# An encoder layer on eight cores: attention scores in three sets of two banks, and the work around them reordered

### Which function is being tuned?

```python
h = rms_norm(x, norm_mix)
q, k, v, zg, qm, gate_logits = split(h @ w_in)      # 1024 | 256 | 256 | 1024 | 512 | 3*2048
q = rope(rms_norm(q per head, q_norm))              # 8 query heads of 128
k = rope(rms_norm(k per head, k_norm))              # 2 key heads
y_attn = softmax(q k^T / sqrt(128)) v @ w_attn_o
u, vv = split(gelu(zg)); vv = rms_norm(vv, sgu_norm)
y_gmlp = (u * (w_spatial @ vv + b)) @ w_gmlp_o      # in chunks of 128 tokens
mem_n = rms_norm(mem, mem_norm)
km, vm = split(mem_n @ w_mem_kv)                    # 4 heads
y_mem = softmax(rms_norm(qm) rms_norm(km)^T / sqrt(128)) vm @ w_mem_o
x = x + (sigmoid(g_a)*y_attn + sigmoid(g_g)*y_gmlp + sigmoid(g_m)*y_mem) @ w_out
h2 = rms_norm(x, norm_ffn)
x = x + square(relu(h2 @ w_ffn_up)) @ w_ffn_down    # 8192 wide
```

### What does the change do?

- Attention: groups of two banks (`GS`), three sets of them (`NB`). The first group's scores are issued ahead of the last but one transpose of the queries, with the query banks permuted so that the banks are free.
- Memory tokens: their mean squares come from a token-major copy (`memN`) on VectorE, the gain is applied without the scale, both inside the attention; the scale (`mem_rs`) is applied after the projection. `mem_stat`, 16 matmuls on TensorE, is gone.
- The roots of the memory branch and the gMLP norm are powers of -0.5 on GpSimd in place of square root (ScalarE) and reciprocal (VectorE). Projections of memory tokens are issued earlier.
- FFN: the squares of the plain block go from VectorE to ScalarE; `b_sum` and `b_dif` are split and reordered; the `a_sums` of the next block of pairs come three residual additions later (five of the last eight in place of two stand before it).
- The output is stored in 17 pieces in place of 4, the last one 512 columns of one chunk.

```diff
-    QB = [0, 2, 6]
+    QB = [2, 6, 0]
-    GS, NB = 3, 2
+    GS, NB = 2, 3
@@ q_mm / q_tr
-            if tt >= 1:
+            if 1 <= tt < 7:
                 q_tr(tt - 1)
@@ scores(g)
-                w.wait_ge(sg("q_scl"), 8)
-                w.wait_ge(sg("q_cp"), 7)
+                w.wait_ge(sg("q_scl"), 7)
+                w.wait_ge(sg("q_cp"), 4 if GS * (g + 1) <= 4 else 7)
@@
-        for g in range(NB):
+        scores(0)
+        q_tr(6)
+        for g in range(1, NB):
             scores(g)
@@ TensorE, after the attention
+        mem_proj(0, 0)
         p3_tr(6)
-        mem_stat()
         zu(4)
+        mem_proj(1, 0)
         p3_tr(7)
         zu(5)
-        mem_proj(0, 0)
+        k_mem_tr(0)
+        mem_proj(0, 1)
         zu(6)
-        mem_proj(1, 0)
+        k_mem_tr(1)
+        mem_proj(1, 1)
         zu(7)
@@ ScalarE
-        def nh_root(n):
-            w.wait_ge(sg("nh_ss"), n + 1)
-            ev(m_sd, m_ss, AF.Sqrt, scale=1.0 / 128.0, bias=eps_col).then_inc(sg("nh_sd"), 1)
@@ GpSimd
+        def nh_power(n):
+            w.wait_ge(sg("nh_ss"), n + 1)
+            w.wait_ge(sg("nh_out"), n)
+            pool.tensor_scalar(out=m_ss, in0=m_ss, scalar1=128.0 * EPS, scalar2=None, op0=ALU.add).then_inc(sg("p_eps"), 1)
+            w.wait_ge(sg("p_eps"), n + 2)
+            pool.tensor_tensor(out=m_rs, in0=m_ss, in1=m_half, op=ALU.pow).then_inc(sg("nh_rs"), 1)
@@ VectorE, in the attention's loop over units
+            if u == 12:
+                mem_squares(0)
+            if u == 13:
+                mem_squares(1)
+                mem_root()
+            if u == 14:
+                mem_gain(0)
+            if u == 15:
+                mem_gain(1)
@@ VectorE, FFN
-                if c == 12 and p < NPR:
-                    a_sums(p)
+                    if (c, t) == (14, 0) and p < NPR:
+                        a_sums(p)
@@ stores
-        for cg in range(4):
-            w.wait_ge(sg("xdown"), 96 + 8 * (cg + 1))
-            sp.dma_start(out=outT[:, 4 * cg:4 * cg + 4, :], in_=xres[:, 4 * cg:4 * cg + 4, :]).then_inc(sg(f"d_out{cg}"), 16)
+        for c in range(15):
+            w.wait_ge(sg("xdown"), 96 + 2 * (c + 1))
+            sp.dma_start(out=outT[:, c, :], in_=xres[:, c, :]).then_inc(sg("d_out"), 16)
+        for t in range(2):
+            w.wait_ge(sg("xdown"), 127 + t)
+            sp.dma_start(out=outT[:, 15, t * 512:(t + 1) * 512], in_=xres[:, 15, t * 512:(t + 1) * 512]).then_inc(sg("d_out"), 16)
```

More of the change, by code:

```diff
@@ L70, in build @@
     memT_d = din("memT", [128, 16, 256])
+    memN_d = din("memN", [2, 128, 2048])
     wmkv_d = din("wmkv", [128, 16, 1024])
@@ L203, in build @@
     wmkv = B(44, [16, 1024], BF16)
-    memT = B(76, [16, 256], F32)
+    memN, memN_sq = B(124, [2048], F32), B(132, [2048], F32)
+    memT = B(124, [8, 256], F32)
     uT = B(92, [4, 1024], F32)
[L206 to L210, removed]
+    memn = B(132, [16, 256], BF16)
+    mem_ss, mem_rs = small[:, 4:6], small[:, 6:8]
+    mem_ms, m_half = small[:, 8:10], small[:, 12:16]
+    m_sq, m_qn = B(76, [512], F32), B(78, [512], F32)
+    m_ss, m_rs = B(80, [4], F32), B(80.5, [4], F32)
+    qmn = [B(81, [512], BF16), B(82, [512], BF16)]
     gt1 = [B(196, [512], F32), B(200, [512], F32)]
     gt2 = [B(198, [512], F32), B(202, [512], F32)]
-    mrs, mrs2 = B(204, [256], F32), B(205, [256], F32)
     vg = [B(76 + 2 * i, [512], F32) for i in range(8)]
@@ L441, in values @@
             for j in (3, 0, 1, 2):
+                if u == 0 and mine[0][1] == 0:
+                    w.wait_ge(sg("q_scl"), 8)
                 if mine[0][1] == 0:
@@ L450, in values @@
             return m
-        for g in range(NB):
+        scores(0)
+        q_tr(6)
+        for g in range(1, NB):
             scores(g)
-        w.wait_ge(sg("const"), 5)
+        w.wait_ge(sg("const"), 6)
         ahead = NB
@@ L465, in tensor_program @@
                 m = values(g, u)
-            if g == (NS - 33) // GS:
-                m.then_inc(sg("v_half"), 1)
         def p3_mm(tt):
@@ L502, in zu @@
             m.then_inc(sg("zu_mm"), 1)
[L504 to L509, removed]
         def mem_proj(mt, half):
@@ L515, in mem_proj @@
             w.wait_ge(sg("d_wmkv"), 32)
-            w.wait_ge(sg("mem_sd"), 1)
-            w.wait_ge(sg("nh_ps"), 8)
+            if half == 1:
+                w.wait_ge(sg("nh_ps"), 7 + mt)
             for c in range(16):
@@ L757, in up_pair @@
             w.wait_ge(sg("b_sum"), 8)
+            w.wait_ge(sg("h2"), 32)
             w.wait_ge(sg("c22"), p - 1)
@@ L765, in up_pair @@
             product(bb, wt[:, 8:16, c2], h2T[:, 8:16, lo], False)
+            w.wait_ge(sg("b_dif"), 16)
             w.wait_ge(sg("f_u"), p + 1)
@@ L769, in up_pair @@
             w.wait_ge(sg("c21"), p + 1)
+            w.wait_ge(sg("b_sum"), 24)
             product(bb, wt[:, 8:16, c1], b_sum[1], False)
@@ L937, in nh_sq @@
                 w.wait_ge(sg("mem_proj"), n - 7)
+                w.wait_ge(sg("mem_rs"), 1)
             w.wait_ge(sg("nh_ss"), n)
-            ev(m_sq, bank(b), AF.Square).then_inc(sg("nh_sq"), 1)
-        def nh_root(n):
-            w.wait_ge(sg("nh_ss"), n + 1)
-            ev(m_sd, m_ss, AF.Sqrt, scale=1.0 / 128.0, bias=eps_col).then_inc(sg("nh_sd"), 1)
+            if n < 8:
+                ev(m_sq, bank(b), AF.Square).then_inc(sg("nh_sq"), 1)
+            else:
+                ev(m_sq, bank(b), AF.Square, scale=mem_rs[:, n - 8:n - 7]).then_inc(sg("nh_sq"), 1)
         def gelu_in(gi):
@@ L955, in gelu_sig @@
             ev(gt2[gi % 2], gt1[gi % 2], AF.Sigmoid, scale=C2).then_inc(sg("gelu_sig"), 1)
[L957 to L961, removed]
         gelu_in(0)
@@ L965, in scalar_program @@
         nh_sq(0, 6)
-        nh_root(0)
         nh_sq(1, 7)
-        nh_root(1)
         for i in range(1, 4):
@@ L971, in scalar_program @@
                 nh_sq(tt, 6 + tt % 2)
-                nh_root(tt)
             gelu_in(i)
             gelu_sig(i)
[L975 to L980, removed]
+        nh_sq(8, KMB[0])
         gelu_in(4)
         gelu_sig(4)
+        nh_sq(9, KMB[1])
         gelu_in(5)
         gelu_sig(5)
-        nh_sq(8, KMB[0])
-        nh_root(8)
+        w.wait_ge(sg("mem_proj"), 3)
+        ev(vm[:, 0], bank(VMB[0]), AF.Copy, scale=mem_rs[:, 0:1]).then_inc(sg("vm_cp"), 1)
         gelu_in(6)
         gelu_sig(6)
-        nh_sq(9, KMB[1])
-        nh_root(9)
+        w.wait_ge(sg("mem_proj"), 4)
+        ev(vm[:, 1], bank(VMB[1]), AF.Copy, scale=mem_rs[:, 1:2]).then_inc(sg("vm_cp"), 1)
         gelu_in(7)
         gelu_sig(7)
-        for mt in range(2):
-            w.wait_ge(sg("mem_proj"), 3 + mt)
-            ev(vm[:, mt], bank(VMB[mt]), AF.Copy).then_inc(sg("vm_cp"), 1)
         def m_exp(u):
             w.wait_ge(sg("m_scores"), u + 1)
-            ev(pm_[u], bank(MSB[u % 2], 2).rearrange("p (a b) -> p a b", b=512), AF.Exp, scale=SCALE).then_inc(sg("m_exp"), 1)
+            ev(pm_[u], bank(MSB[u % 2], 2).rearrange("p (a b) -> p a b", b=512), AF.Exp, scale=SCALE * 128.0).then_inc(sg("m_exp"), 1)
         def zv_sq(tt):
@@ L1005, in zv_sq @@
             ev(vsq, vg[tt], AF.Square).then_inc(sg("v_sq"), 1)
-        def zv_root(lo, hi):
-            w.wait_ge(sg("v_ss"), hi)
-            ev(vsd[:, lo:hi], vss[:, lo:hi], AF.Sqrt, scale=1.0 / 512.0, bias=eps_col).then_inc(sg("v_sd"), 1)
         def zv_gelu(tt):
@@ L1034, in scalar_program @@
         zv_sq(4)
-        zv_root(0, 4)
         zv_gelu(7)
@@ L1048, in scalar_program @@
         zv_sq(7)
-        zv_root(4, 8)
         for it in range(32):
@@ L1073, in scalar_program @@
                 ev(rsq[a % 2], bank(4 + jj % 2), AF.Relu).then_inc(sg("relu"), 1)
+                w.wait_ge(sg("relu"), a + 1)
+                if a == 0:
+                    w.wait_ge(sg("out_mm"), 32)
+                ev(hid[:, jj, t * 512:(t + 1) * 512], rsq[a % 2], AF.Square).then_inc(sg("hid"), 1)
         def square_to_hid(p, k, of):
@@ L1119, in vector_program @@
         dve.memset(w32m, 1.0 / 32.0).then_inc(sg("const"), 1)
+        dve.memset(m_half, -0.5).then_inc(sg("const"), 1)
         dve.memset(V[:, :, 128:129], 1.0).then_inc(sg("const"), 1)
@@ L1264, in vector_program @@
                 q_sum(tt + 1)
+            if tt == 7:
+                q_copy(6)
             q_rope(tt)
-            if tt >= 1:
+            if 1 <= tt < 7:
                 q_copy(tt - 1)
@@ L1295, in out_norm, with mem_squares, mem_root, mem_gain @@
                 bc(o_rec[u % 2].unsqueeze(2), [128, 4, 128]), ALU.mult).then_inc(sg("o_done"), 1)
+        def mem_squares(mt):
+            w.wait_ge(sg("d_mem"), 16 * (mt + 1))
+            own()
+            tt_(memN_sq, memN, memN, ALU.mult).then_inc(sg("mem_sq"), 1)
+            w.wait_ge(sg("mem_sq"), mt + 1)
+            dve.reduce_sum(out=mem_ss[:, mt:mt + 1], in_=memN_sq, axis=AX.X).then_inc(step.up(), 1)
+        def mem_root():
+            own()
```

(94 more changed lines are left out.)

### What did one profiled run look like?

One profiled execution on the slowest core, in us unless ns is written; L12 is line 12 of the kernel. 1 busy time (PEld: TensorE's weight loads), 2 busy tenths in 40 slices (PEclk: granted clock), 3 DMA queues, 4 the chain that ended last, 5 costly groups with the idle time before them and its releaser, 6 DMA issues.

```text
span 2450.3 us, 36044 instructions; the slowest of 8 cores (2438.0 to 2450.3 us)
## 1 busy us (share of the span) xinstructions
PE 2330.0 (95%) x14460; PEld 1189.7 (49%) x14460; DVE 833.0 (34%) x1368; ACT 974.2 (40%) x1165; POOL 51.9 (2%) x101
## 2 busy tenths in 40 slices
PE   5999998999999978799999999999989989999998
PEld 2444445777777633344444444444434434444443
DVE  2666573111100153522222221573244225323521
ACT  3666548999999835211111111222014003201400
POOL 1000000000000000000000000000000000000000
PEclk8999998999999989899999999999999999999999
DMA  9999605000010321355444456344534435343444
GB/s 187 176 186 184 117 5 119 28 27 27 18 24 14 70 35 35 56 90 84 81 69 69 82 109 153 69 69 70 86 70 86 72 66 103 70 77 73 91 103 137
DMA packets 27570, 201.53 MB, mean 82 GB/s; under 512 B 2960, under 2 KB 3216, under 8 KB 15120
## 3 DMA queue, kind: packets, MB, share of 16 engines
q0 software_dynamic: 13968, 153.26, 36.7%
q1 hardware_dynamic: 13440, 45.97, 5.9%
HBM read 344.09 MB, written 8.39 MB: 144 GB/s over the span
## 4 chain that ended last, share of the span: by engine, by line
PE 70%; ACT 19%; DVE 4%; DMA 3%; issue 3%; POOL 0%; DVEq 0%; ACTq 0%; POOLq 0%
PE psum L303 54%; ACT arena L810 18%; PE psum L752 15%; DVE arena L1110 2%; DMA arena<-wup 2%; DMA arena<-xT_all 1%; PE psum L329 1%; PE psum L306 1%; ACT L810 1%; PE psum L445 0%; DVE arena L1343 0%; DVE arena L1531 0%; DVE arena L1354 0%; DVE arena L1423 0%; DVE arena L1536 0%
## 5 line engine op out<-in xcount | busy, mean ns | idle before, releaser
L303 PE MATMUL psum<-arena 128*128 128x512 bf16 (+2 forms) x7844 | 1748.9, 377 | 90.6 <-DVE arena L1110 29.2
L303 PEld LDWEIGHTS psum<-arena 128*128 128x128 bf16 (+1 forms) x7844 | 745.1, 100 | 918.6 <-issue 142.2
L810 ACT ACTIVATE arena<-psum 128x1536 bf16<-128x1536 f32 (+4 forms) x568 | 600.3, 1181 | 1015.4 <-PE psum L752 515.6
L1110 DVE TENSOR_TENSOR arena<-arena,psum 128x512 f32<-128x512 f32 x392 | 269.1, 687 | 904.5 <-PE psum L303 730.7
L752 PE MATMUL psum<-arena 128*128 128x512 bf16 x1680 | 363.4, 379 | 5.4 <-DVE arena L1110 5.4
L810 ACT ACTIVATE arena<-arena 128x512 bf16<-128x512 f32 (+5 forms) x360 | 271.9, 766 | 242.6 <-DVE arena L1110 149.9
L1110 DVE TENSOR_TENSOR arena<-arena 128x512 f32<-128x512 f32 (+8 forms) x548 | 339.6, 659 | 59.3 <-DMA arena<-wup 24.2
L445 PEld LDWEIGHTS psum<-arena 128*128 128x128 bf16 x4096 | 260.5, 97 | 82.2 <-issue 1.9
L445 PE MATMUL psum<-arena 128*128 128x129 bf16 x4096 | 289.4, 219 | 0.3 <-ACT arena L810 0.3
L752 PEld LDWEIGHTS psum<-arena 128*128 128x128 bf16 x1680 | 164.2, 98 | 204.1 <-issue 6.3
L1282 DVE COPY arena<-psum 128x129 f32<-128x129 f32 x16 | 4.7, 292 | 393.3 <-PE psum L445 393.3
(11 more groups left out here) (45 smaller groups left out, 186.3 us busy)
## 6 DMA issues: line engine op xcount, KB each, us to landing
arena<-wp POOLq DMA_DIRECT2D x16, 2048.0 KB, 15.9
arena<-wup POOLq DMA_DIRECT2D x16, 2048.0 KB, 15.1
arena<-wdn POOLq DMA_DIRECT2D x16, 2048.0 KB, 15.3
arena<-xT_all POOLq DMA_DIRECT2D x30, 1024.0 KB, 13.0
arena<-wq SPq DMA_DIRECT2D x16, 512.0 KB, 14.2
arena<-xT_own SPq DMA_DIRECT2D x16, 512.0 KB, 3.5
arena<-wout POOLq DMA_DIRECT2D x4, 2048.0 KB, 17.8
arena<-xT_own SPq DMA_DIRECT2D x8, 1024.0 KB, 16.2
```

Of the source, the lines that this page charges most:

```text
L303: return pe.matmul(out, lhsT=lhsT, rhs=rhs, start=start, stop=stop)
L810: return act.activation(out=out, in_=in_, func=func, **kw)
L1110: return dve.tensor_tensor(out=out, in0=in0, in1=in1, op=op)
```

### How long did it take before?

| | |
|---|---|
| median of 3 runs | 2451.75 us (2449.76 to 2585.27) |
| profiled execution | 2452.11 us |
| its span, the slowest core | 2450.3 us (cores 2438.0 to 2450.3) |
| mean granted TensorE clock of that core | 0.981 |
| TensorE matmul busy | 2330.0 us (95%) |
| ScalarE busy | 974.2 us (40%) |
| VectorE busy | 833.0 us (34%) |
| attention, 376 to 843 us: TensorE / ScalarE busy | 461.62 / 461.50 of 467 us |

### What did the forecast say?

The prediction gave each of five places its own bound, with ScalarE busy 461.5 of 467 us in the attention and TensorE as full. Its terms, 10 - 8 - 16 - 17 - 3 - 3 = -37, gave 2415 us, range 2392 to 2442.

### Did it help?

The kernel now needs 2.4% less time.

The changed kernel takes 2392.14 us (median of 4 runs, 2391.79 to 2392.88); the kernel before took 2451.09 us beside it (median of 3). The ratio is 0.9761, with a 95% interval of 0.9742 to 0.9780: 59.0 us less, 2.4%. On every core the span is now 2385.2 to 2391.3 us.

A forecast was written before the change was run, and what follows sets the result against it.

The forecast's parts named there:

- Block boundaries: FFN: at each of three block boundaries TensorE waited about 6 us for late sums of weights; three more blocks ahead cover that, -17.
- Memory branch: Memory branch: 12.6 us of table loads and 6.3 us of memory normalisation go, GpSimd's powers take some back, -16.
- Attention: Attention: ScalarE has no gaps, 512 x 0.915 = 468 us replace 459; a third set of banks can't win back the +10.
- Start of the attention: Ahead of the first exponential: ScalarE idled 8.25 us for scores behind the last transposes; with scores first, -8.
- The reordered sums at the FFN's start: Start of the FFN: reordering the sums there gains 3 us, -3.
- the smaller last store: End of the kernel: last store, issued at 2443.75 of 2450.3 us, is now an eighth as large, -3.
- The strongest rival: Attention: exponentials of 1,024 columns don't overlap, 1.02 us each, +64 in place of +10, about 2469 us; slower had 0.04.

### Why was the prediction right in its direction and too small in its size?

The forecast was 2415 us, from six terms that summed to -37; the range reached down to 2392, and the kernel took 2392.1, -59. Each term had its direction right, but a gain of over 2% was held less likely than one within it (0.28 against 0.68). That the time lies inside the range, by 0.1 us, is luck: two terms were mis-sized the same way, and they make up 19 of the 22 us that the sum was off.

**Main cause of the gain: TensorE sets the time, and five of its waits went.** Two parts of the change carry 47 of the 59 us. With the weight sums alone put back to their earlier place, ahead of six residual additions, the kernel took 2415.8 us, +23.7; with the preparation of the memory tokens put back behind the attention, and with it `mem_stat` and the old order of their projections, it took 2415.7 us, +23.5. Together with the roots on GpSimd (3.0) and the two-bank groups (-7) the parts that were tried make 43 us; the start of the attention, the FFN's start and the end, which weren't, are 17 by trace, and the beginning takes 1.4 back.

**Block boundaries: forecast -17, by trace -25.** At three block boundaries of the FFN TensorE waited for residual additions that stood behind late weight sums. The prediction counted the three waits (18.07 us by the trace) and stopped there. It left out that TensorE runs slow behind such a wait, 7 us in all, although the line that it rested on shows it: at 1788.47 us nine matmuls took 4.00 us, some 0.43 us apart, where in a steady run they are 0.216 us apart. 0.43 us for 512 columns is the lower clock level, 1.2 GHz, and 0.216 the upper, 2.4 GHz. The Trainium skill, "TensorE: Matmul & The Clock Gate", section "Wait — 56ns, not 53.3ns?", gives 426.7 and 215.7 ns start to start for 512 columns at its two levels; the trace agrees, with 0.43 and 0.216 us. A run with the sums put back and, in each of the three waits, 26 matmuls whose results nothing reads settled it: the additions still stood behind the late sums, but TensorE's clock stayed at 1.00, and the kernel took 2410.7 us in place of 2415.8, of which at most 1.6 us is that the extra work is shorter than the wait.

**Memory branch: forecast -16, by trace -27.** The step that failed was to size it by the shares of single lines of the chain, 12.6 us of table loads and 6.3 us of scaling, less an unknown price of GpSimd's powers. The reading that fits is TensorE's own: it stood still 7.42 us for the squares of the memory tokens and 9.90 us for their scaling, ran `mem_stat` (16 matmuls that summed the squares), and was slow after both waits. Preparing the tokens on VectorE inside the attention took all of that away; VectorE, the third busy time in this line of the kernel before, was busy only 54 of 467 us there:

```profile
376.00:843.00 467.00, 461.62 (x5125) 334.86 (x5126) 54.20 (x96) 461.50 (x343) 1.58 (x3) 0.99 0.15 36
```

The table loads, which the prediction held to be most of it, hardly counted: with the roots back on ScalarE there were 19 of them in place of 5 in that stretch, 18 us more of ScalarE, and the kernel took 2395.1 us, +3.0. Most of them lay beside TensorE's projections, in which it was busy 76.5 of 78.1 us. That is their price with the tokens prepared early; in the old order, with the roots on GpSimd, the first wait was 6.45 us in place of 7.42. A chain that ends last passes through an engine also where another engine would have been as late, so its shares are no price of a line.

**Attention: forecast +10, by trace +8.9.** Right, and for the stated reason. ScalarE bounds the attention and pays the fixed part of an exponential 170 times more: 512 x 0.917 us in place of 342 x 1.343. With groups of three banks put back and all else kept, the kernel took 2384.6 to 2385.4 us, 7 us less than the changed kernel, and ScalarE was busy 459.8 us in place of 469.8. The claim that a third set of banks can't win anything back was a little too strong: ScalarE's waits for TensorE were 2.4 us with it and 5.0 without. But half of the 5.0 stands ahead of the second exponential, after a first that came early, and the kernel before, with two sets and a later start, also had 2.4: the third set won back about what the early start had cost. So the part that gives the change its name is a loss that the others cover. The Trainium skill, "ScalarE: Activation LUTs", section "What ACT_TABLE_LOAD costs", states 186 ns + 0.833 ns a column for an activation with immediate scale and bias, with 93 ns of overlap back to back. An estimate from these figures of the Trainium skill is 0.946 us an exponential of 1,024 columns and 1.373 us of 1,536; the traces have 0.917 and 1.343, the same step by columns and 30 ns less of fixed cost.

**Start of the attention: forecast -8, by trace -8.2.** The first exponential now follows ScalarE's last query scaling at once (its table load has no idle time before it), as its scores no longer stand behind transposes that wait for VectorE. This wasn't tried alone; with three banks put back, the first exponential was as early, 371.72 us.

**The reordered sums at the FFN's start (-3) and the smaller last store (-3): by trace -4.6 and -4.3.** At the FFN's start the squares also moved to ScalarE, so which of the two won the 4.6 isn't shown. After the last matmul 3.2 us remain in place of 7.5. Neither was tried alone.

**The strongest rival**, exponentials of 1,024 columns that don't overlap and cost 1.02 us each (2469 us in all), didn't come: fifteen of them in a row took 14.40 us. The memory exponentials in the trace of before, two in 1.81 us, had given the right pace.

### What carries over to other kernels?

Where TensorE sets the time, sum its own idle stretches and what each costs behind it at the lower clock; the shares of other engines on the chain of waits don't give that price (14 table loads that were 18 us of ScalarE cost 3 us). Small preparations for a later stage belong into an earlier one in which their engine has room, and work that waits for a late transfer belongs behind whatever the bounding engine needs next. When a change has many parts, undo them one by one: here the part it was named for cost 7 us, and two that sounded minor gave over 23 each.

### What did the runs show of the hardware?

- A wait of about 6 us cost TensorE 1.5 to 2.7 us more behind it, in matmuls some 0.43 us apart; with extra matmuls in the wait the granted clock stayed at 1.00 (0.97 without, over the same 124 us). The extra matmuls at three places took 5 us off 2416.
- GpSimd's power of 128x4 took 1.04 us and its addition 0.23 us. Here that is no slower than a square root that needs a table load ahead of it (1.28 and 0.30 us, and 0.18 us of reciprocal).
- An early-issued stream of matmuls can leave a hole one step later: with two sets of banks, the second exponential waited 2.50 us behind transposes, after a first that came early. The line of that run's timeline:

```profile
375.68 2.79 ACT L809 ACTIVATE arena<-psum 128x1536 bf16<-128x1536 f32 x2 [2.50 <-PE psum L305]
```
